# GpSimd takes the wait for the last block's stores ahead of the gathers of block t+4

**Profile.** One profiled execution on the slowest core, in us unless ns is written; L12 is line 12 of the kernel. 1 busy time (PEld: TensorE's weight loads), 2 busy tenths in 40 slices (PEclk: granted clock), 3 DMA queues, 4 the chain that ended last, 5 costly groups with the idle time before them and its releaser, 6 DMA issues.

```text
span 1277.5 us, 23463 instructions
## 1 busy us (share of the span) xinstructions
PE 1213.6 (95%) x7460; PEld 1089.3 (85%) x7460; DVE 816.0 (64%) x1686; ACT 428.8 (34%) x593; POOL 648.2 (51%) x551
## 2 busy tenths in 40 slices
PE   6999999999999969999999999999999999999983
PEld 7999999857886569999999999999999999989931
DVE  6565738298999236666656656656656656656638
ACT  5253534443432013323333323323333332332323
POOL 6222212003667356667666656666666666666310
PEclk9999999998999979999999999999999999999997
DMA  8111110512340599999999999999999999999754
GB/s 283 50 37 47 50 37 30 191 65 100 130 155 5 196 322 347 347 377 363 355 365 360 353 365 355 357 356 355 345 360 349 349 357 347 340 343 337 245 147 160
DMA packets 86405, 320.38 MB, mean 251 GB/s; under 512 B 18144, under 2 KB 34581, under 8 KB 61409
## 3 DMA queue, kind: packets, MB, share of 16 engines
q1 hardware_dynamic: 56991, 250.68, 51.0%
q0 software_dynamic: 29072, 68.82, 21.9%
q10 hardware_dynamic: 306, 0.40, 0.1%
HBM read 278.71 MB, written 53.16 MB: 260 GB/s over the span
## 4 chain that ended last, share of the span: by engine, by line
DMA 37%; PE 25%; issue 16%; DVE 9%; POOL 8%; ACT 3%; POOLq 1%; ACTq 0%; DVEq 0%; SPq 0%
DMA routed_rows<-ysb,to_row 34%; PE bank L121 6%; PE bank L122 6%; PE bank L123 6%; POOL xg L824 6%; PE bank L972 4%; PE bank L450 2%; POOL expert_list L799 1%; DMA win_raw<-in_w_in 1%; DVE routed L1476 1%; POOL routed_rows L855 1%; DVE h L1160 1%; DVE routed L1464 1%; DVE h L1158 1%; DVE h L1143 1%
## 5 line engine op out<-in xcount | busy, mean ns | idle before, releaser
L972 PEld LDWEIGHTS bank<-xT,wgu 128*128 128x128 f32 x4096 | 523.4, 192 | 21.5 <-issue 13.3
L972 PE MATMUL bank<-xT,wgu 128*128 128x164 f32 (+1 forms) x4096 | 527.1, 290 | 13.2 <-DVE sh L1261 12.8
L824 POOL DMA_INDIRECT xg<-h_rows,from_row x320 | 354.3, 1107 | 123.8 <-issue 95.8
L855 POOL DMA_INDIRECT routed_rows<-ysb,to_row x96 | 150.8, 1571 | 179.9 <-issue 179.9
L1119 ACT ACTIVATE ysb<-bank,of_row 128x512 f32<-128x512 f32 x64 | 44.0, 688 | 425.7 <-DVE to_row L1343 380.1
L1390 DVE TENSOR_TENSOR wd_lo<-wd_raw,wd_hi 128x1024 fp32r<-128x1024 f32 x128 | 151.1, 1222 | 37.3 <-ACT wd_hi L1110 36.8
L121 PE MATMUL bank<-hT_hi,win_hi 128*128 128x348 f32 x384 | 124.6, 325 | 9.6 <-ACT hT_hi L484 9.6
L1110 ACT ACTIVATE wd_hi<-wd_raw 128x1024 fp32r<-128x1024 f32 x128 | 127.9, 1048 | 1.4 <-issue 0.6
L122 PE MATMUL bank<-hT_lo,win_hi 128*128 128x348 f32 x384 | 124.3, 324 | 0.0
L123 PE MATMUL bank<-hT_hi,win_lo 128*128 128x348 f32 x384 | 123.9, 323 | 0.0
L1348 DVE STREAM_TRANSPOSE xT<-xg 128x1536 f32<-128x1536 f32 x64 | 96.4, 1506 | 34.3 <-DMA xg<-h_rows,from_row 34.2
(11 more groups left out here) (220 smaller groups left out, 1691.1 us busy)
## 6 DMA issues: line engine op xcount, KB each, us to landing
wgu<-in_w_gu SPq DMA_DIRECT2D x128, 1024.0 KB, 9.0
wd_raw<-in_w_down SPq DMA_DIRECT2D x64, 1024.0 KB, 7.9
win_raw<-in_w_in SPq DMA_DIRECT2D x16, 512.0 KB, 4.0
xg<-h_rows,from_row POOLq DMA_INDIRECT x320
hT_raw<-in_hT SPq DMA_DIRECT2D x8, 520.0 KB, 8.0
wout_raw<-in_w_out SPq DMA_DIRECT2D x1, 4096.0 KB, 12.9
h_in<-in_h_rows SPq DMA_DIRECT2D x8, 512.0 KB, 4.0
h_rows<-h SPq DMA_DIRECT2D x8, 512.0 KB, 2.7
```

The source lines that it names most:

```text
L824: pool.indirect_dma_start(out=xg[b][:, g, :], out_offset=None, in_=h1_quarters, in_offset=bass.IndirectOffsetOnAxis(ap=from_row[b][:, g:g ...
L855: pool.indirect_dma_start(out=routed_rows, out_offset=bass.IndirectOffsetOnAxis(ap=to_row[b][0:r, half:half + 1], axis=0), in_=ysb[b][0:r, ...
L972: mm = pe.matmul(bank[:, 2 * f + half, 0:BLOCK[b]], wgu[b][:, f, k, c:c + P], xT[b][:, k, 0:BLOCK[b]], start=(k == 0), stop=(k == KT - 1))
```

**Old kernel.**

| what | before |
|---|---|
| time, median of 3 runs | 1282.81 us |
| profiled execution: time, span of its records | 1279.28 us, 1277.5 us |
| TensorE matmuls (PE), busy | 1213.6 us, 95% of the span |
| VectorE (DVE), busy | 816.0 us, 64% |
| GpSimd (POOL), busy | 648.2 us, 51% |
| gathers into `xg` (L824) | 320, mean 1107 ns, 354.3 us |
| stores from `ysb` (L855) | 96, mean 1571 ns, 150.8 us |
| transposes of a block (L1348) | 64, one for each block |
| share of the chain that ended last in DMA | 37%, of it 34% in the stores to `routed_rows` |

**Computes.**

```python
def body(b, acc):
    rows = lax.dynamic_slice(row_tok, (b * EXPERT_BLOCK,), (EXPERT_BLOCK,))
    rw = lax.dynamic_slice(row_w, (b * EXPERT_BLOCK,), (EXPERT_BLOCK,))
    e = block_e[b]
    gu = x_pad[rows] @ w_gu[e]
    y = ((jax.nn.silu(gu[:, :f]) * gu[:, f:]) @ w_down[e]) * rw[:, None]
    return acc.at[rows].add(y)
...
acc = lax.fori_loop(0, n_blocks, body, jnp.zeros((n + 1, d), xt.dtype))
```

**Patch.** GpSimd's wait for the stores of block t-1 and the signal `ysb_free` move from behind the gathers of block t+4 to ahead of them. Nothing else is changed.

```diff
         for i, j, more in steps(pool):
             t, b = i + j, j % 2
+
+
+            pool.wait_ge(y_stored[1 - b], stores_to(i, j - 1))
+            pool.sem_inc(ysb_free, 1)
             if more >= 4:
                 pool.wait_ge(xT_ready, t + 3)
                 pool.sem_inc(pool_pass, 1)
                 fetch(i, j + 4)
-
-
-
-            pool.wait_ge(y_stored[1 - b], stores_to(i, j - 1))
-            pool.sem_inc(ysb_free, 1)
             pool.wait_ge(y_act, t + 2)
             pool.sem_inc(pool_pass, 1)
             pool.wait_ge(y_dve, YS[1] + before(YS, i, j + 1))
```

**After the run.** New time over old: 1.2435, so slower.

The changed kernel takes 1599.94 us, the median of 10 runs (1577.31 to 1617.12), against 1281.11 us for the kernel before, also of 10 runs: slower by about 319 us. The ratio of 1.2435 (95% interval 1.2375 to 1.2495) is of the runs within 1.5% of each kernel's fastest alone, and by it the loss is 312 us. The profiled execution of the changed kernel took 1615.34 us, with a span of 1613.6 us.

The account below looks back on a forecast made before the run. GpSimd's in-order round was taken to bound the kernel: landings at about 7.3 us, going on, gathers and stores make 34.6 us, 10.2 more; 30 rounds add about 306 us, giving 1590 us, range 1450 to 1730.

Parts of the forecast that it names:

- GpSimd keeps TensorE's pace before, so what it loses the kernel loses: In the expert loop TensorE is almost without gaps and GpSimd keeps the same pace, 24.37 us per two blocks.
- Both overlaps end, landings and gathers come in series: Four gathers and six gathers, each run inside a store's landing before, would come after GpSimd's wait for that landing.
- The round would be 34.6 us, with a landing at about 7.3 us and 1.1 us to go on: GpSimd's round of two blocks: two landings, going on, gathers and stores in series, 10.2 us more than before.
- Landings are shorter once the round is slower: Weight loads would leave the DMA engines free part of the time, so a store lands in about 7.3 us.
- An earlier signal gains little: Giving `ysb_free` earlier in GpSimd's program gains little, because the signal already comes soon after the landing; no size given.
- Landings might shrink to 2.2 us and the time stay at 1283 us: Strongest not-slower case: landings nearly all queueing, round stays 24.4 us, TensorE sets the time; chance of within 0.2% 0.03.

**Why the prediction was right.**

The main cause of the slowdown is that GpSimd, which works in order, waits until the stores that it has just issued have landed (until their data have arrived) before it gathers, where the gathers used to run during that landing. With that wait alone moved ahead of the gathers the kernel took 1521.39 us, 240 of the 319 us lost; with the wait left behind the gathers and only the signal moved it took 1294.64 us.

- *GpSimd keeps TensorE's pace before, so what it loses the kernel loses.* Right. Its round of two blocks grew from 24.08 to 35.64 us on average, and 30 times the difference, 347 us, is about the 336 us between the two profiled executions. With half of the up products left out of the changed kernel the time was 1577.85 us: TensorE no longer sets it.
- *Both overlaps end, landings and gathers come in series.* Right. From a store to the next gather GpSimd took 1.74 us (large block) and 1.96 us (small block) before, and takes 8.91 and 10.09 us after. Moved with its signal for the large block's stores alone the wait cost 125 us, for the small block's alone 154 us, together 279 of the 312 us that the ratio of 1.2435 gives.
- *The round would be 34.6 us, with a landing at about 7.3 us and 1.1 us to go on.* Near, and partly by luck. The 7.3 us was worked out from no row. The landings with the way on were put at 8.4 us each and average 9.5 us, 2.2 us more in a round; the gathers with the way to the store were put at 15.8 us and take 14.7 us. The sum counted about 1.1 us for GpSimd to go on twice for each block, behind the landing and again ahead of the store; in the changed kernel the store follows the last gather after 0.30 us. The two errors have opposite signs, and 34.6 + 2.2 - 1.1 is about the 35.6 us measured.
- *Landings are shorter once the round is slower.* Right in direction: the median in the stretch that was read fell from 9.6 to 8.4 us. The reason given, that weight loads leave the DMA engines free, is only partly borne out: with the up weights cut to one eighth the time from the large block's last store to the next gather stayed at 8.89 us. Nor does less traffic by itself mean a shorter landing: from 700 to 1100 us the median was 8.5 us at 229 GB/s in the changed kernel and 6.6 us at 264 GB/s with the wait alone moved.
- *An earlier signal gains little.* The step was wrong in sign. It gains nothing by itself (1294.64 us, 13 us over the kernel before, with four buffers and a longer loop body), and on top of the moved wait it costs 79 us: 1599.94 us against 1521.39 us with the signal put back behind the gathers. About a third of the 3.5 us that it adds to a round is gathers that start while a subtraction of VectorE runs and are drawn out by it; the rest is longer waits for landings, whose reason stays open.
- *Landings might shrink to 2.2 us and the time stay at 1283 us.* This did not come about; even with the loads of up weights cut to one eighth the median landing was 7.9 us and the time 1540.11 us.

**What to carry to other kernels.**

On an engine that works in order, the place of a wait is paid for by everything behind it: put independent work, here gathers for a later block, between issuing a store and waiting for it, and count what each order hides (about 6 and 8 us of gathers a round here). To let a consumer go earlier, take away what it depends on, with more buffers, and leave the wait where the time is already filled; then look whether the earlier consumer gains anything at all, as here it did not. Price such a move by the round of the engine that waits: landing, way on, and the work that was hidden, added up.

**What the runs showed of the hardware that was not expected.**

- A gather that GpSimd starts while VectorE subtracts one tile in SBUF, the core's on-chip memory, from another is drawn out. It is the order that decides: in the changed kernel's loop all 58 gathers of over 1.15 us started after a subtraction of 1.22 us had begun and ended 2.09 to 2.12 us after its start, however late they started; the 53 that started before one and ran beside it took 1.02 us at most. With the wait alone moved the 24 drawn-out gathers ended 2.09 or 2.10 us after the subtraction's start. The Trainium skill (SBUF — State Buffer, section Who interferes with whom) says that a VectorE instruction with two SBUF inputs contends with a GpSimd instruction that reads SBUF. The trace fits this, if a gather counts as one, which takes its row numbers from an SBUF tile. The same section infers that descriptor generation isn't held up by such an instruction; these gathers are held up all the same, and whether in that read or in the descriptors isn't shown.
- An indirect store with an addition takes long to land even beside less traffic: 7.9 us at the median with the up-weight loads cut to one eighth and the core's DMA at 144 GB/s, against 10.2 us at 355 GB/s in the kernel before over the same 700 to 1100 us. The shortest median of these runs, 6.6 us, came at 264 GB/s, with the wait alone moved.
- TensorE's granted clock fell in the changed kernel's loop (0.87 in 700 to 1100 us, 1.00 before). After 4.33 us of idle the 512-column matmuls from 1031.07 us followed each other about every 0.43 us, the lower level of 1.2 GHz, and from 1035.74 us every 0.23 to 0.25 us, the level of 2.4 GHz. It cost little if anything here: with half of the up products left out the clock was lower still, 0.81, and the kernel took 1577.85 us, no longer than the changed kernel.
